# Two ends of a macaron encoder layer reordered, and the first backward scan fed from SBUF instead of scratch DRAM

### What is the reference?

```python
def reference(x, ...):
    h = x + 0.5 * swiglu(rmsnorm(x, n1), wg1, wu1, wd1)           # d_ff = 2816
    u = rmsnorm(h, n_mix)
    z_pool, q, i, f_fwd, f_bwd, g = split(u @ w_in, 6)            # 512 columns each
    y_pool = pool_mixer(z_pool, pool_w, pool_scale)               # windows 2, 4, 8, 16, minus itself
    # HGRN2, 4 heads of 128: S_t = diag(f_t) S_(t-1) + k_t v_t^T, o_t = S_t^T q_t,
    # k = 1 - f, v = i; once forward and once from the end, with gates of their own; summed
    o = scan(q, 1 - f_fwd, i, f_fwd) + flip(scan(flip(q), flip(1 - f_bwd), flip(i), flip(f_bwd)))
    y_hgrn = rmsnorm_per_head(o) * silu(g)
    h = h + concat(y_pool, y_hgrn) @ w_out
    h = h + 0.5 * swiglu(rmsnorm(h, n2), wg2, wu2, wd2)
    return rmsnorm(h, n_final)
```

### What does the change do?

At the start, ScalarE waits for each quarter of a block of x by itself, GpSimd asks for the first weight group after block 0 of x has landed and for groups 1 to 3 after block 1, the sums of weight groups 0 and 1 stand later in VectorE's program, and the first product waits for the first sum of inputs, the second for all four. At the join, the backward scan of the last block reads the values from the tile of phase p (`Vp`) and its first two chunks add the forward results from `OFp`; their loads are gone, the gate loads stand at step 3 instead of 12, and the phase c weight loads wait for that scan's last output. At the end, the last block is stored in four parts, each after two normed tiles.

```diff
             gu_mm(pe, z, i - 1, "P4", z.bb[(i - 1) % 2], X22, T4, False)
         elif slot == 3 and i < NU:
             pe.wait_ge(s_seed, (p, i))
+            if i == 0:
+                pe.wait_ge(s_xs, (p, 0, 3))
             gu_mm(pe, z, i, "P6", z.bb[i % 2], S2, T2, False)
         elif slot == 4 and i < NU:
             gu_mm(pe, z, i, "P2", z.ab, X12, B21, False)
...
         elif m >= RING:
             pe.wait_ge(d_w7[SLOTA[i]], i)
         if m == 0:
-            pe.wait_ge(s_xs, ("a", q, 3))
+            pe.wait_ge(s_xs, ("a", q, 0 if q == 0 else 3))

     za.ready = ready_a

...
         for t in (0, 1):
             r, b = m - apart(q) * t, 2 * q + t
             if 0 <= r < 4:
-                if r == 0:
-                    for s in range(4):
-                        act.wait_ge(d_x[t][s], b)
+                act.wait_ge(d_x[t][r], b)
                 for k in (2 * r, 2 * r + 1):
                     norm_square(act, nma, "a", b, k, XA[t].v(k * BT, BT))
             elif r == 7:
...
     def dve_a(dve):
         for m in range(NF):
             dve_norm_a(dve, 0, m)
-            if m in (7, 8):
-                sums_a(dve, m - 7)
+            if m == 8:
+                sums_a(dve, 0)
+            elif m == 20:
+                sums_a(dve, 1)
         for i in range(NU + 1):
             q, m = divmod(i, NF)
             for slot in range(7):
...
         pool.memset(cst[:, 1:8], -0.5).then_inc(s_const, "half")
         pool.memset(ones[:], 1.0).then_inc(s_const, "ones")
         pool.dma_start(ident[:], ident_d).then_inc(d_ident, 0)
-        for i in range(4):
-            if i == 2:
-                pool.wait_ge(d_x[1][3], 1)
+        pool.wait_ge(d_x[0][3], 0)
+        load_raw_a(pool, 0)
+        pool.wait_ge(d_x[1][3], 1)
+        for i in (1, 2, 3):
             load_raw_a(pool, i)
         for m in range(NF):
             pool_norm_a(pool, 0, m)
...
     def tbank(i):
         return cbank(i, 3)[:].bitcast(BF16)[:, 0:512]

+    def values(i, j, n):
+
+        return Vp.v(CH[j] * 512 + n * 128, 128) if i == 0 else Vt[j % 2].v(n * 128, 128)
+
     def pe_keys(pe, i, j):
         if j > 0:
             pe.wait_ge(s_kt, ("c", i, j - 1))
...
             mm = pe.matmul(cbank(i, 0)[:, n * 128:(n + 1) * 128], KPc.v(n * BT + c * 128, 128), QPc.v(n * BT + c * 128, 128), True, True)
         mm.then_inc(s_full, ("c", "s", i, j))
         pe.wait_ge(s_kt, ("c", i, j))
-        pe.wait_ge(d_v[j % 2], (i, j))
+        if i > 0:
+            pe.wait_ge(d_v[j % 2], (i, j))
         if (i, j) != (0, 0):
             pe.wait_ge(s_add, ("c",) + chunk_was(i, j))
         if (i, j) == (1, 0):
             pe.wait_ge(s_add, ("p", NB - 1, 3))
         for n in range(4):
-            mm = pe.matmul(cbank(i, 1)[:, n * 128:(n + 1) * 128], KTc.v(c * 512 + n * 128, 128), Vt[j % 2].v(n * 128, 128), True, True)
+            mm = pe.matmul(cbank(i, 1)[:, n * 128:(n + 1) * 128], KTc.v(c * 512 + n * 128, 128), values(i, j, n), True, True)
         mm.then_inc(s_full, ("c", "kv", i, j))

     def dve_decay(dve, i, j):
...
         for n in range(4):
             out = cbank(i, 2)[:, n * 128:(n + 1) * 128]
             pe.matmul(out, QPc.v(n * BT + c * 128, 128), Sbc.v(n * 128, 128), True, False)
-            mm = pe.matmul(out, PTc[j % 2].v(n * 128, 128), Vt[j % 2].v(n * 128, 128), False, True)
+            mm = pe.matmul(out, PTc[j % 2].v(n * 128, 128), values(i, j, n), False, True)
         mm.then_inc(s_full, ("c", "o", i, j))


...
     def dve_both(dve, i, j):
         o = OFt[j % 2]
         dve.wait_ge(s_full, ("c", "o", i, j))
-        dve.wait_ge(d_of[j % 2], (i, j))
-        dve.tensor_tensor(o.ap, cbank(i, 2)[:, :], o.ap, ALU.add).then_inc(s_osum, (i, j))
+        if i > 0 or j > 1:
+            dve.wait_ge(d_of[j % 2], (i, j))
+            f = o
+        else:
+
+            dve.wait_ge(s_of, (NB - 1, CH[j]))
+            f = OFp[CH[j] % 2]
+        dve.tensor_tensor(o.ap, cbank(i, 2)[:, :], f.ap, ALU.add).then_inc(s_osum, (i, j))

     def act_osquare(act, i, j):
         act.wait_ge(s_osum, (i, j))
...
             norm_power(pool, "c", t - 1)

     def sp_chunk(sp, d_t, T, src, i, j, freed):
-        if i > 0 or j >= 2:
+        if (i > 0 or j >= 2) and not (d_t is d_v and i == 1 and j < 2):
             freed(sp, (i, j - 2) if j >= 2 else (i - 1, j + 2))
         c = CH[j]
         sp.dma_start(T[j % 2].ap, src[CORD[i]][:, c * BT:(c + 1) * BT]).then_inc(d_t[j % 2], (i, j))
...
         sp_chunk(sp, d_v, Vt, V_d, i, j, lambda sp, w: sp.wait_ge(s_full, ("c", "o") + w))

     def sp_og(sp, i, j):
-        sp_chunk(sp, d_of, OFt, OF_d, i, j, lambda sp, w: sp.wait_ge(s_mx, w))
+        if i > 0 or j > 1:
+            sp_chunk(sp, d_of, OFt, OF_d, i, j, lambda sp, w: sp.wait_ge(s_mx, w))
         sp_chunk(sp, d_g, Gt, G_d, i, j, lambda sp, w: sp.wait_ge(s_mx, w))

     def sp_kp(sp, i):
...
                 if u == 0:
                     if i > 0:
                         sp_og(sp, i, 1)
-                elif u in (3, 5):
+                elif u in (3, 5) and i > 0:
                     sp_v(sp, i, (u + 1) // 2)
                 if u in (5, 7):
                     sp_og(sp, i, (u - 1) // 2)
...
             sp_step(sp, b, s)
             if s == 1:
                 sp.wait_ge(s_full, ("p", "u", 24 * NB - 1))
-                sp.wait_ge(d_vs, NB - 1)
-                sp_v(sp, 0, 0)
-                sp_v(sp, 0, 1)
                 sp.wait_ge(d_kps, NB - 1)
                 sp_kp(sp, 0)
                 sp.wait_ge(d_qps, NB - 1)
                 sp_qp(sp, 0)
             elif s == 3:
                 sp.dma_start(WO.ap, WO_d).then_inc(d_woi, 0)
-            elif s == 12:
                 for r in (4 * NB - 2, 4 * NB - 1):
                     sp.wait_ge(d_gf[r % 2], r)
-                    sp.wait_ge(d_ofs[r % 2], r)
                 sp_og(sp, 0, 0)
                 sp_og(sp, 0, 1)
+            elif s == 12:
                 sp_h(sp, 0)
         join(sp, step, sp_side)
         p_done(sp)
         sp_pl(sp, 0)
+        sp.wait_ge(s_full, ("c", "o", 0, 3))
         for i in range(RC_):
             f = f_of(i)
             sp.dma_start(WC[SLOTC[i]].ap, W7_d[1][:, f * 7 * WQ:(f + 1) * 7 * WQ]).then_inc(d_w7[SLOTC[i]], ("c", i))
...
                     sp.wait_ge(d_out, i - 2)
                 load_x(sp, zd, i + 1, H2_d)
             if i > 0:
-                sp.wait_ge(s_u, ("d", i - 1, 7))
                 if i > 1:
                     sp.wait_ge(d_out, i - 2)
-                sp.dma_start(out_d[CORD[i - 1]], zd.xs[(i - 1) % 3].ap).then_inc(d_out, i - 1)
-        sp.wait_ge(d_out, NB - 1)
+                if i < NB:
+                    sp.wait_ge(s_u, ("d", i - 1, 7))
+                    sp.dma_start(out_d[CORD[i - 1]], zd.xs[(i - 1) % 3].ap).then_inc(d_out, i - 1)
+
+        for h in range(4):
+            sp.wait_ge(s_u, ("d", NB - 1, 2 * h + 1))
+            sp.dma_start(out_d[CORD[NB - 1]][:, 2 * h * BT:(2 * h + 2) * BT], zd.xs[(NB - 1) % 3].v(2 * h * BT, 2 * BT)).then_inc(d_res[h % 3] if h < 3 else d_out, ("last", h))
+        for h in range(3):
+            sp.wait_ge(d_res[h], ("last", h))
+        sp.wait_ge(d_out, ("last", 3))
```

### Where does the old version spend its time?

How to read it: one execution, slowest core, us unless ns; L and a number is a source line. 1 busy time by engine, 2 the same in 40 slices (tenths; PEclk the granted TensorE clock), 3 DMA queues, 4 the chain that set the end, 5 groups by cost and what they waited for, 6 DMA issues and landing times.

```text
span 4845.6 us, 76883 instructions; the slowest of 8 cores (4824.6 to 4845.6 us)
## 1 busy us (share of the span) xinstructions
PE 4513.6 (93%) x23448; PEld 2127.8 (44%) x23448; DVE 2742.0 (57%) x4071; ACT 1868.3 (39%) x3178; POOL 1686.2 (35%) x1559
## 2 busy tenths in 40 slices
PE   4999999999999998999996499999999999999998
PEld 2444444444444444444443244444444444444443
DVE  5745565552444446888887656656665664244444
ACT  3545555554211114555553144444444444311111
POOL 2444444444000005777775133433433434300000
PEclk9999999999999999999997699999999999999999
DMA  8666765658777543333334664764765765744442
GB/s 194 196 196 193 214 192 179 191 153 213 248 240 249 206 161 114 110 109 105 114 101 139 208 196 162 246 202 161 238 206 173 234 201 159 224 176 188 195 187 111
DMA packets 202288, 882.23 MB, mean 182 GB/s; under 512 B 23072, under 2 KB 31648, under 8 KB 174240
## 3 DMA queue, kind: packets, MB, share of 16 engines
q1 hardware_dynamic: 192096, 836.26, 50.4%
q0 software_dynamic: 9792, 41.06, 5.6%
HBM read 598.99 MB, written 319.29 MB: 190 GB/s over the span
## 4 chain that ended last, share of the span: by engine, by line
PE 78%; DVE 10%; issue 6%; DMA 4%; ACT 1%; POOL 0%; DVEq 0%; SPq 0%; ACTq 0%; POOLq 0%
PE bank L62 77%; DVE arena L74 4%; DVE arena L71 3%; DMA arena<-OF 1%; DVE arena L80 1%; DMA W7a<-arena 1%; DMA arena<-x 1%; DVE arena L83 1%; ACT arena L68 1%; PE bank L65 1%; DVE sst L86 0%; DVEq L59 0%; DMA arena<-KP 0%; SPq L92 0%; DMA OF<-arena 0%
## 5 line engine op out<-in xcount | busy, mean ns | idle before, releaser
L62 PE MATMUL bank<-arena 128*128 128x512 bf16 (+1 forms) x21640 | 4454.8, 367 | 190.5 <-DVE arena L71 81.6
L62 PEld LDWEIGHTS bank<-arena 128*128 128x128 bf16 x21640 | 2023.5, 98 | 2493.7 <-issue 290.6
L71 POOL TENSOR_TENSOR arena<-arena 128x512 bf16<-128x512 f32 (+5 forms) x1002 | 1312.3, 1315 | 1637.9 <-DVE arena L74 795.2
L68 ACT ACTIVATE arena<-bank 128x512 f32<-128x512 f32 (+1 forms) x1824 | 1084.8, 597 | 1668.8 <-PE bank L62 1642.8
L74 DVE SCALAR_TENSOR_TENSOR arena<-bank,arena 128x512 f32<-128x512 f32 x960 | 661.8, 689 | 1693.3 <-PE bank L62 1661.6
L68 ACT ACTIVATE arena<-arena 128x512 f32<-128x512 f32 (+1 forms) x960 | 570.1, 623 | 1056.4 <-DVE arena L74 917.5
L71 DVE TENSOR_TENSOR arena<-arena 128x512 f32<-128x512 f32 (+4 forms) x768 | 589.6, 773 | 188.7 <-ACT arena L68 162.1
L71 POOL TENSOR_TENSOR nst<-nst,cst 128x4 f32<-128x4 f32 x64 | 66.5, 1039 | 1201.5 <-DVE nst L77 1201.5
L74 DVE SCALAR_TENSOR_TENSOR arena<-arena,nwt 128x512 bf16<-128x512 f32 (+1 forms) x512 | 432.0, 882 | 11.0 <-ACT arena L68 11.0
L68 ACT ACTIVATE bank<-bank 128x512 f32<-128x512 f32 x352 | 205.1, 583 | 145.6 <-PE bank L62 145.6
L83 DVE TENSOR_TENSOR_SCAN arena<-arena 128x516 f32<-128x516 f32 x128 | 195.0, 1523 | 12.4 <-POOL arena L77 12.1
(11 more groups left out here) (34 smaller groups left out, 530.6 us busy)
## 6 DMA issues: line engine op xcount, KB each, us to landing
arena<-W7b SPq DMA_DIRECT2D x134, 896.0 KB, 7.2
HT<-arena SPq DMA_DIRECT2D x352, 256.0 KB, 3.4
arena<-HT SPq DMA_DIRECT2D x64, 1408.0 KB, 8.9
arena<-W7a SPq DMA_DIRECT2D x84, 896.0 KB, 7.4
H<-arena SPq DMA_DIRECT2D x32, 2048.0 KB, 15.8
arena<-x SPq DMA_DIRECT2D x64, 512.0 KB, 11.0
arena<-x SPq DMA_DIRECT2D x16, 2048.0 KB, 18.5
arena<-H SPq DMA_DIRECT2D x32, 1024.0 KB, 10.2
```

What stands on the lines that cost most here:

```text
L62: return Ins(self.e and self.e.matmul(out, lhsT=lhsT, rhs=rhs, start=start, stop=stop, **kw))
L68: return Ins(self.e and self.e.activation(out=out, in_=in_, func=func, **kw))
L71: return Ins(self.e and self.e.tensor_tensor(out=out, in0=in0, in1=in1, op=op))
```

### What were the times without the change?

| what | value |
|---|---|
| median of 3 runs | 4850.01 us |
| the profiled execution's own time / its span | 4847.13 us / 4845.6 us |
| spans of the 8 cores | 4824.6 to 4845.6 us |
| TensorE (PE) busy | 4513.6 us, 93% of the span |
| VectorE / ScalarE / GpSimd busy | 57% / 39% / 35% |
| chain that ended last: PE, DVE, issue, DMA | 78%, 10%, 6%, 4% |
| PE busy from 0 to 80 us | 18.8 of 80 us |
| PE busy from 2640 to 2800 us (p ends, c begins) | 77.0 of 160 us |
| PE granted clock from 2640 to 2680 us | 0.50 |

### What was predicted before the run?

Where the change acts, waits in front of TensorE were taken as the bound; the other 95% of the span, with TensorE busy, was untouched. 8 + 11 + 3 = 22 us (0.45%) off 4850 gave 4828 us, range 4812 to 4842.

### Faster or slower?

About level: a run takes 0.27% less time than it did.

The kernel got a little faster. The median is 4841.35 us over 20 runs (4830.55 to 5370.56) against 4854.26 us for the kernel before (20 runs), and the ratio is 0.9973, with a 95% interval of 0.9965 to 0.9981: 0.27%, or 13 us, where I had forecast 22. On this chip and on that of most of the experiments some executions ran with a whole die (cores 0 to 3 or 4 to 7) at a lower granted clock; they are left out of the ratio, and on the second chip I compare the mean span of cores 4 to 7 over the executions in which that die did not. The profiled execution of the changed kernel took 4838.85 us, its span is 4837.3 us.

A forecast was written before the change was run, and what follows sets the result against it.

The forecast's parts named there:

- Start: Kernel start: block 0 squared about 9 us earlier, TensorE's steady work about 10; later loads take back 2: 8 us.
- Join: At the join: TensorE waits of 10.28 and 6.05 us go, forward-result loads give back about 5: 11 us.
- End: End of the span: store in four parts, three under VectorE's work, saves about 3 of its 6.2 us.
- The feared opposite: Earlier loads at start and join collide with stores, new DMA waits eat both gains, later weight groups come later: 4855 us.

### Why was the prediction right in its direction and too large?

The main cause of the 13 us is that three waits at the seams of the kernel got shorter, and their gains add. On a second chip the mean span of cores 4 to 7 fell by 7.4 us with the changes at the start alone, by 6.7 us with those at the join and the end alone, and by 14.8 us with all (standard errors 1.6, 1.8 and 2.0). TensorE's work is the same 23448 matmuls.

**Start, forecast as 8 us: right in size, in part by luck.** I said that ScalarE waited for a whole block of x while two weight loads shared the DMA engines, that the work would begin 10 us earlier, with the data of block 1 as the new limit near 25 us, and that 2 us would be lost to later loads. It began 9.2 us earlier, and 7 us of that stood at 2000 us on cores 4 to 7 of the second chip (7.3 with the start alone, 6.8 in a second trace of the changed kernel). The data of block 1 did not become the limit: on core 6 its squares began at 17.11 us and were released by VectorE, as before. Taken apart, ordering the weight loads behind x brought the first steady product 7.7 us forward and the waits by quarters 3.1. But with the order alone TensorE then stopped for 2.4 to 7.4 us for ScalarE in front of the second weight group, and only 2.8 us of lead were left at 2000 us; the quarters removed that stop, and it took both to keep 7 (one trace each, on a third chip).

What took 2 us back was not the loads, so that the term came out right is luck. From the first steady product to 2000 us TensorE was idle for 61.6 us, and for 63.2 in the kernel before. But all eight cores in each of four traces with the whole new start show a stretch at a granted clock of 0.81 near 65 us. On cores 4 to 7 of the second chip it is 15.2 us long and costs 2.9 us by itself (15.2 times 0.19); on the others it is 7 to 15 us long.

**Join, forecast as 11 us: this is the step that failed, and it was the size of the term.** I counted two waits of one core, 10.28 us in front of the second output of the scan and 6.05 us for the reloaded values, as gone, and 5 us as given back by the load of later forward results. The mechanism was right at the join: the waits for reloaded data went, the pooled rows' store moved up with the scan, and a load of forward results did come late (VectorE waits 2.15 us for it). But from the end of the projections to the first output column the kernel took 68.0 us instead of 73.8, as a mean over the cores: 5.9 us less before rounding. Two things made the term too large.

The 10.28 us wait had something else right behind it. Behind the addition VectorE still has 2.9 us of short operations up to the end of the masking that TensorE waits for; and the copy it adds waits for the store of an earlier result, queued behind 2 MB of weights. With that load cut to an eighth TensorE's wait went from 4.78 to 3.45 us only, so most of what remained is VectorE's order. And the rows were those of the slowest core: there the join went from 78.7 to 69.7 us, 9.0 us less, much nearer to the 11. From the second to the third square of the scan's outputs, the step that holds the 6.05 us wait, core 6 took 10.4 us where the mean of eight cores was 8.6, and after the change the mean is 7.5.

Some of the 5.9 us was also given back later, which the sum had at nothing. From the first ScalarE copy of phase c's products to the last ScalarE instruction TensorE was idle for 71.4, 71.2 and 71.1 us in three traces with the old join (a fourth, at a granted clock of 0.86 over all, is left out), and for 73.5, 73.4, 74.4 and 74.0 us in four with the new one (means of eight cores): 2.6 us more. VectorE's waits for reloaded forward results rose from 2.6 to 3.2 us to 4.4 to 6.2 us over the same stretch. So the join was worth about 3 us in the end, and the spans agree: 6.7 us for join and end together (with a standard error of 1.8), of which the end is 3.7. Why these loads come later is not shown; no run took the parts of the change at the join apart.

**End, forecast as 3 us: 3.7 us**, the same on every core within 0.1. From VectorE's last operation to the end of the span it is 3.0 us with the store of a quarter, and it was 6.7 us with that of the whole block.

**What the sum left out.** 7, 6 and 4 make 17 us; less the 2.6 us given back in phases c and d that is about 14, as the parts (14.1) and the whole (14.8) gave on the second chip. On the first chip it was 13, and the one profiled execution there had further stretches at 0.81 up to 1000 us and shows only 3.8 us of lead at 2000 us. Whether the change brings those is open: the one trace of the kernel before on that chip has none, but on the second chip cores 0 to 3 have them with the old start too. The feared opposite, gains spent in new DMA waits, did occur in small, though the waits that grew were for forward results and not, up to 2000 us, for the later weight groups.

### What carries over to other kernels?

A wait read from one row is worth only the distance to the next thing that would have held the engine anyway: before counting it, list what the releasing engine still has in its program between the release and the awaited operation, and read the same step on all cores, not on the slowest. Then follow the gain to the end of the kernel: of 5.9 us at the join about 3 were left. When a store or a load sits alone at the start or end of a kernel, order it first and cut it. 1 MB weight loads taken out of the way of the first input brought the first steady product 7.7 us forward, but only 2.8 us of that lasted; with the waits for the input cut into quarters too, 7 us did. Four parts instead of one at the end gave 3.7 us on every core. To judge a gain of a few tenths of a per cent on eight cores, compare the same instruction in both traces and the granted clock beside it; the span of the slowest core mixes both.

### What did the runs show of the hardware that was not expected?

The granted clock has a value between its two levels. In 15 us with TensorE fully busy it did 59 matmuls of 128x512 at 0.81 and 70 at 1.00. Neighbouring cores (0 and 1, 2 and 3, and so on) enter and leave these stretches together, within 0.21 us in five traces, less closely in the one that ran at 0.86 over all. In that one cores 0, 1, 4 and 5 had them from near 65 us on, and cores 2 and 3, of the same die as 0 and 1, none until 1675 us. They were on 32 of 32 cores near 65 us when all cores had their steady matmuls 9 us earlier and ran on, on 4 of 8 when the start was only 3.1 us earlier and TensorE ran on, and on none of 8 when TensorE stopped once for 2.4 to 7.4 us. What brings them is not settled. Running on is not enough by itself, as the 4 cores without them show, and in the kernel before core 0, which ran 23.86 us on end from 60.15 us at a granted clock of 1.00. The two starts with only a part of the change have one trace each.
